# Squares of a prompt head, summed over partitions in two fp32r passes instead of one fp32 product

## What was changed

For heads 0 to 6 ScalarE computes the squares twice from PSUM, once to float32 (`RSN`) and once rounded to fp32r (`SQ_HI`); VectorE subtracts the two into an fp32r remainder (`SQ_LO`); TensorE multiplies both with fp32r ones and adds them in PSUM. Head 7 keeps the fp32 product. The ones are written a second time at the start, by ScalarE, as fp32r in place.

```diff
@@ squares_sum(h), TensorE
-                pe.wait_ge(on_sq, h + 1)
                 if h:
                     pe.wait_ge(on_ln, h)
-                pe.matmul(PS[:, 1 if h < NH - 1 else 4, :], ONES[:, :], RSN[:, h, 0:SEQ], start=True, stop=True
-                          ).then_inc(on_mm, 1)
+                if h < NH - 1:
+                    pe.wait_ge(on_lo, h + 1)
+                    pe.matmul(PS[:, 1, :], ONES_R[:, :], SQ_HI[:, :], start=True, stop=False)
+                    pe.matmul(PS[:, 1, :], ONES_R[:, :], SQ_LO[:, :], start=False, stop=True).then_inc(on_mm, 1)
+                else:
+                    pe.wait_ge(on_sq, h + 1)
+                    pe.matmul(PS[:, 4, :], ONES[:, :], RSN[:, h, 0:SEQ], start=True, stop=True).then_inc(on_mm, 1)
@@ start of ScalarE
             ahead(0, 0, True)
+            act.wait_ge(ones_ready, 2)
+            act.activation(ONES_R[:, :], ONES[:, :], ACT.Copy).then_inc(ones_ready, 1)
@@ values_out(h), ScalarE
                 act.activation(OF[:, h, 0:SEQ], PS[:, 7, :], ACT.Copy).then_inc(of_ready, 1)
-                act.activation(RSN[:, h, 0:SEQ], PS[:, 7, :], ACT.Square).then_inc(on_sq, 1)
+                if h < NH - 1:
+                    act.activation(RSN[:, h, 0:SEQ], PS[:, 7, :], ACT.Square)
+                    act.activation(SQ_HI[:, :], PS[:, 7, :], ACT.Square).then_inc(on_sq, 1)
+                else:
+                    act.activation(RSN[:, h, 0:SEQ], PS[:, 7, :], ACT.Square).then_inc(on_sq, 1)
@@ VectorE
+            def squares_lo(h):
+
+                dve.wait_ge(on_sq, h + 1)
+                if h:
+                    dve.wait_ge(on_mm, h)
+                dve.tensor_tensor(SQ_LO[:, :], RSN[:, h, 0:SEQ], SQ_HI[:, :].bitcast(F32), ALU.subtract
+                                  ).then_inc(on_lo, 1)
+
@@ the loop over blocks, VectorE
                 weights(n)
                 if n == 0:
                     ahead((UB["kv"] + 9) // 2, 1)
+                if h and qb == 1:
+                    squares_lo(h - 1)
                 if h > 1 and qb == 0:
                     head_scaled(h - 2)
```

More of the change, by code:

```diff
@@ L107, in trunk_kernel @@
         IDN = new("IDN", [P, P])
-        ONES = new("ONES", [P, P])
+        ONES_R = new("ONES_R", [P, P], F32R)
+        ONES = ONES_R[:, :].bitcast(F32)
         LNG = new("LNG", [P, 6, KT])
@@ L125, in trunk_kernel @@
         ACC = at("ACC", [P, T], F32, off_ft + 3 * T * 4)
+        SQ_HI = at("SQ_HI", [P, SEQ], F32R, off_ft)
+        SQ_LO = at("SQ_LO", [P, SEQ], F32R, off_ft + T * 4)
         MSQ = SQ[:, 0, :]
@@ L384, in trunk_kernel @@
         on_sq = sem("on_sq")
+        on_lo = sem("on_lo")
         on_mm = sem("on_mm")
@@ L715, in bias_line @@
                 pe.wait_ge(const_loaded, 16 * 11)
-                pe.wait_ge(ones_ready, 2)
+                pe.wait_ge(ones_ready, 3)
                 for h in range(2):
```

## The program it belongs to

```python
def diff_mixer(x, pos, k_past, v_past, k_new, v_new, w_q, w_o, lam_vecs, subln_g, rel_bias, lambda_init):
    ...
    o = diff_attention(q, pos, k_past, v_past, k_new, v_new, rel_bias, lam).astype(jnp.float32)
    o = o * lax.rsqrt(jnp.mean(o * o, -1, keepdims=True) + LN_EPS) * subln_g * (1.0 - lambda_init)
    return o.reshape(b, t, DIFF_W).astype(x.dtype) @ w_o
```

## Where the time went without the edit

| what | value |
|---|---|
| time, median of 3 runs | 2409.26 us (2407.65 to 2410.31) |
| the profiled execution, its own time | 2407.1 us |
| its span in the trace | 2405.3 us |
| TensorE busy in the span | 2355.4 us (98%) |
| VectorE busy | 1057.4 us (44%) |
| ScalarE busy | 853.5 us (35%) |
| window 1906 to 1918 us: TensorE, VectorE, ScalarE busy | 12.00, 9.27, 8.77 us of 12 |
| the same for 1942 to 1954 us | 7.93, 5.93, 6.59 us of 12 |

### Profiler output for the unedited kernel

One profiled execution on the slowest core, in us unless ns is written; L12 is line 12 of the kernel. 1 busy time (PEld: TensorE's weight loads), 2 busy tenths in 40 slices (PEclk: granted clock), 3 DMA queues, 4 the chain that ended last, 5 costly groups with the idle time before them and its releaser, 6 DMA issues. The chain is left out here.

```text
span 2405.3 us, 45219 instructions
## 1 busy us (share of the span) xinstructions
PE 2355.4 (98%) x19353; PEld 2231.8 (93%) x19353; DVE 1057.4 (44%) x1322; ACT 853.5 (35%) x1132; POOL 72.1 (3%) x147
## 2 busy tenths in 40 slices
PE   8999999999999999999999999999999999999997
PEld 8999999898988999999999999999886579999997
DVE  3233246554453755333347333246214767333244
ACT  3332225445344435222125222225312746222223
POOL 1000000101011000000000000000000000000000
PEclk9999999999999999999999999999999999999998
DMA  5522222545455322222222222222898922222221
GB/s 178 127 87 89 95 84 84 201 183 199 137 218 178 112 88 89 87 87 87 97 88 97 87 87 87 94 86 95 306 348 297 390 109 85 88 94 98 84 97 49
DMA packets 62313, 317.29 MB, mean 132 GB/s; under 512 B 7691, under 2 KB 7739, under 8 KB 40675
## 3 DMA queue, kind: packets, MB, share of 16 engines
q1 hardware_dynamic: 46226, 260.13, 30.1%
q0 software_dynamic: 15952, 55.22, 7.2%
HBM read 287.37 MB, written 27.95 MB: 131 GB/s over the span
## 5 line engine op out<-in xcount | busy, mean ns | idle before, releaser
L1497 DVE TENSOR_TENSOR WL<-WR,WH 128x2048 fp32r<-128x2048 f32 x184 | 421.7, 2292 | 746.5 <-ACT WH L1059 746.5
L684 PE MATMUL PS<-XH,WH 128*128 128x260 f32 x3616 | 734.6, 284 | 7.1 <-ACT SG L1085 4.8
L684 PE MATMUL PS<-XH,WL 128*128 128x260 f32 x3616 | 728.4, 283 | 0.0
L684 PE MATMUL PS<-XL,WH 128*128 128x260 f32 x3616 | 727.1, 283 | 0.0
L684 PEld LDWEIGHTS PS<-XH,WH 128*128 128x128 f32 x3616 | 557.8, 188 | 20.0 <-issue 18.9
L684 PEld LDWEIGHTS PS<-XH,WL 128*128 128x128 f32 x3616 | 557.2, 188 | 0.0
L684 PEld LDWEIGHTS PS<-XL,WH 128*128 128x128 f32 x3616 | 556.0, 188 | 0.0
L1059 ACT ACTIVATE WH<-WR 128x2048 fp32r<-128x2048 f32 x184 | 351.3, 1909 | 422.7 <-PE PS L684 305.9
L684 PE MATMUL PS<-HH,WH 128*128 128x260 f32 x1400 | 290.8, 284 | 3.5 <-DVE X L1507 1.7
L684 PE MATMUL PS<-HL,WH 128*128 128x260 f32 x1408 | 289.2, 282 | 0.0
L684 PE MATMUL PS<-HH,WL 128*128 128x260 f32 x1400 | 288.0, 282 | 0.0
(11 more groups left out here) (252 smaller groups left out, 1989.6 us busy)
## 6 DMA issues: line engine op xcount, KB each, us to landing
WR<-w_in SPq DMA_DIRECT2D x88, 1024.0 KB, 4.8
WR<-w_out SPq DMA_DIRECT2D x32, 1024.0 KB, 4.9
WR<-w_ret_in SPq DMA_DIRECT2D x24, 1024.0 KB, 4.8
PG<-cache_v SPq DMA_DIRECT2D x34, 512.0 KB, 5.9
SB<-state POOLq DMA_DIRECT2D x32, 512.0 KB, 5.4
state_s<-SB POOLq DMA_DIRECT2D x32, 512.0 KB, 5.1
PG<-cache_kt SPq DMA_DIRECT2D x32, 512.0 KB, 4.7
KPG<-cache_kt SPq DMA_DIRECT2D x32, 512.0 KB, 7.7
```

The lines of the kernel that those rows point to most:

```text
L684: mm = pe.matmul(PS[:, base + 2 * c + h, 0:HALF], w[:, r, k, c * P:c * P + P], tile(a, k0 + k, h), start=(first and k == 0 and n == 0), st ...
L1497: dve.tensor_tensor(WL[:, r, :, :], WR[:, r, :, :], WH[:, r, :, :].bitcast(F32), ALU.subtract).then_inc(lo_ready, 1)
```

## Measured

Run time stayed within half a per cent, up by 0.17%.

The changed kernel takes 2413.58 us (median of 14 runs, 2410.85 to 2416.72), the kernel before, in runs beside it, 2409.2 us (2407.65 to 2410.31). The ratio is 1.0017, with a 95% interval of 1.001 to 1.0024: 4.4 us more, and clear of noise.

A forecast was written before the change was run, and what follows sets the result against it. It took TensorE as the loop's limit, its saving lost waiting for VectorE: 0.2 us in the first head, 0.7 in each of five, 1.1 in the last, about 4.8, with hand-over 5.5; 2414.8 us, range 2410 to 2419.5.

The forecast's parts named there:

- TensorE limits the loop before the change: Loop over 32 blocks of prompt attention: TensorE busy all the time in the window from 1870 to 1930 us.
- What TensorE saves: Sum over partitions: 1.13 us in fp32, 0.48 in two fp32r passes; at most 7 x 0.65 = 4.6 us.
- What TensorE saves is spent waiting: In the loop's heads, VectorE's delay comes round, so the time TensorE gains from the shorter sum goes into waits.
- VectorE 1.1 us late and without a pause from there to the weights, slack 0.4, 0.7 left per head: Head's last block: subtraction delays the scores 1.1 us; 0.4 us slack before TensorE turns the weights leaves 0.7.
- The first head: First of the seven heads: two VectorE operations fewer, so it loses only about 0.2 us.
- The last head: Last of the seven heads: no cache products, TensorE not the limit, so the whole 1.1 us is lost.
- Sum: Loss over the seven heads: about 4.8 us, with some hand-over time 5.5 us.
- hand-over time: Allowance added to the seven heads' loss, taking it from about 4.8 to 5.5 us.
- The other side: VectorE's pause in each head absorbs its delay and TensorE's shorter sum counts: 2405 us; no chance of its own given.
- The chances: Whole kernel: faster by over 0.2% 0.04, within 0.2% 0.40, slower by over 0.2% 0.56.
- The copy of the ones at the start is hidden: Kernel start: the copy of the ones hides under the first weights' split; no time was added for it.

## Looking back

### Why the prediction was right

The main cause of the measured 4.4 us is VectorE's subtraction, which in program order stands ahead of the bias addition of the head's last block and has to wait for ScalarE's second square. It makes that bias addition 1.04 us late in each head, the last block's weights 0.96 us late, and TensorE, which turns (transposes) these weights next, 0.62 us. A head, from one head's copy of its values out of PSUM to the next, takes 12.40 us in place of 11.79. With the same work and only the subtraction put behind that bias addition, a head took 11.97 us.

What the kernel before has to spare is read from the traces, in us behind the copy of a head's values out of PSUM:

| kernel | VectorE begins the last block's weights | TensorE turns them | us for a head |
|---|---|---|---|
| before | 5.68 | 6.83 | 11.79 |
| the change | 6.64 | 7.45 | 12.40 |
| subtraction put behind the bias addition | 6.21 | 7.02 | 11.97 |
| ScalarE's second square alone | 6.17 | 6.97 | 11.93 |
| the subtraction alone | 6.15 | 6.96 | 11.91 |
| TensorE's shorter passes alone | 5.68 | 6.48 | 11.44 |

In each of the four slower kernels of the table the weights are later by 0.34 to 0.35 us more than the turning is. That is the slack: TensorE came to these weights 0.40 us after they were done, and it needs 0.05 to 0.06 of it to start on them. It explains why the two additions cost 0.14 and 0.12 us singly and 0.61 together: singly they make the weights 0.49 and 0.47 us late, less one slack each; in the change they stand one behind the other, 0.96 us late, less the same slack once. Put behind the bias addition the subtraction runs beside ScalarE's later exponentials, and the weights are only 0.53 us late.

That VectorE keeps its order is what makes one wait hold up the work behind it. The Trainium skill, "PSUM — Partial Sum Buffer", section "Engine vs sequencer instructions", says that "ScalarE/VectorE/GpSimdE queues are strict FIFO". The traces agree: the scores that the bias addition needs were started by TensorE at the copy of the values, as before, and the addition still began only 0.61 us after the subtraction had.

Point by point:

- TensorE limits the loop before the change: right, but by little. Over five heads it was busy for 58.93 of 58.93 us, and with the shorter passes alone heads came closer, 11.44 us. There VectorE's weights were the limit, so 0.35 us per head was all that a faster TensorE could gain here.
- What TensorE saves: this is the term that was mis-sized. The prediction took 1.13 us for the fp32 sum and 0.48 for the two passes, 0.65 us per head and at most 4.6 us in all. With the passes alone the sum went from 0.96 to 0.57 us (start to the next product's start), 0.39 per head, and the loop was 2.0 us shorter. The 1.13 is the length of the record, and the next product started 0.17 us before its end. It did no harm, since this term is not in the forecast sum.
- What TensorE saves is spent waiting: right. With the fp32 product put back beside the added work, a head took the same 12.40 us and the kernel 2413.8 us.
- VectorE 1.1 us late and without a pause from there to the weights, slack 0.4, 0.7 left per head: measured 1.04 at the bias addition and 0.96 at the weights (VectorE makes up 0.08 between the two), slack 0.34, and 0.61 left. The five middle heads lost 62.01 - 58.93 = 3.08 us, forecast 3.5.
- The first head, with two VectorE operations fewer, was to lose 0.2 us: it lost 0.11 (11.84 to 11.95 us).
- The last head was to lose the whole 1.1 us: from the copy of the seventh head's values out of PSUM to the turning of the last block it took 0.96 us longer than before. To the copy of the eighth head's values it took 1.46 us longer; the other 0.50 is in the last product with the values, which ran partly at half the granted clock in both kernels and for longer in the changed one (4.58 us for its 20 instructions against 4.07, and 2.50 in the heads before it at full clock). The forecast had no such term. From the turning to that copy it was 6.84 to 7.00 us in the four kernels with the subtraction and 5.72 to 6.50 in the three without it, so the 0.50 seems to come with the subtraction; with one trace of each it is not shown.
- Sum: 0.11 + 3.08 + 1.46 = 4.65 us more in the traces, 4.4 us by the medians, 5.5 forecast. The forecast added 0.7 us of hand-over time, which didn't appear: TensorE started 0.06 us after the weights were done, and that is inside the 0.61 per head. That the sum came out as near as it did is in part luck: the 0.50 us that it didn't have stand where it had put the 0.7.
- The other side, VectorE's delay absorbed by its pause and 2405 us: wrong. VectorE's pause in each head, 2.17 us before, became a wait of 2.26 us with the subtraction behind it. And where the shorter passes came alone, with no delay on VectorE, the kernel still took 2407.82 us.
- The chances: "slower by over 0.2%" had 0.56, the largest, and it didn't come. Slower by 0.17% (interval 0.10% to 0.24%) is within 0.2%, which had 0.40.
- The copy of the ones at the start is hidden: TensorE's first product waited for VectorE's split of the first weights, in which the 0.29 us of ScalarE have no part, and it came at 9.95 us, before the change at 10.20. Six kernels with this copy were timed (the change and five with parts of it); less what their loops account for, they differ from before by -0.3, 1.0, -0.1, 0.4, 1.9 and -0.7 us, of both signs and 0.4 in the mean, so a cost of a few tenths isn't excluded.

What stays open: by the times alone the kernel with the subtraction moved (2412.1 us) isn't told apart from the changed one, and the second square alone took 2412.42 us where its loop explains about 1.1 of the 3.0 us.

### What to carry to other kernels

Work put on an engine with idle time isn't free if it has to wait: what counts is where it stands in that engine's order, and whether what stands behind it is needed sooner than what it waits for. Measure the slack between the late result and its user (here 0.34 us per head) before placing work on the chain, since two additions that are nearly free alone can share one slack and cost more together than the sum of both. It also bounds what a faster product can gain: the heads came 0.35 us closer at best. When a faster product leaves its engine waiting, its gain is gone, so look for what the engine waits for next before paying other engines to make it faster.

### What the runs showed of the hardware

Two fp32r passes over 128x512 took TensorE 0.57 us from the first's start to the next product, one fp32 product over the same columns 0.96 us: a factor of 1.7. The first pass alone took 0.34 us to the start of the second. From the end of VectorE's last write of the weights to the start of TensorE's product on them it was 0.05 to 0.06 us in the six traces of the changed kernel and the experiments.

The Trainium skill, "FP8 and Floating Point Precision", section "TensorE Precision Notes", counts 4 passes for true fp32; the trace shows two instructions of the product for each fp32 one, and no run here counts passes inside them.
